# The last norm and the down-projection of a hybrid decoder layer: ScalarE square root and VectorE reciprocal for GpSimd's power, and two PSUM banks for one

## The diff under test

The down-projection accumulates columns 0 to 255 in bank 6 and columns 256 to 511 in bank 4, with products 256 columns wide for those 512 wide, and the last panel's column pieces each signal on their own. ScalarE squares the two halves one after the other, each with the factor 1/sqrt(D) inside; `pair` adds both sums and an epsilon, put in by a product ahead of the last panels, in PSUM. ScalarE takes the square root from there, VectorE the reciprocal. VectorE multiplies each half by the gain as soon as it is squared; the scaling by the reciprocal is then done by VectorE for the first half and by ScalarE for the second, each followed by its output DMA. A square root of a constant is put in on ScalarE after the copy of the gain, ahead of the four squares of the MLP.

```diff
@@ state columns and banks @@
-                        ("sum_a", 4), ("inv_a", 4), ("ss1", 2), ("rs1", 1), ("ss2", 2), ("rs2", 1)):
+                        ("sum_a", 4), ("inv_a", 4), ("ss1", 2), ("rs1", 1), ("ss2", 4), ("eps2", 2), ("rs2", 1), ("root", 1)):
...
+        DOWN = [bank(6, 0, HALF // 2), bank(4, 0, HALF // 2)]
...
+        down_done = sem("down_done")
+        raised, out_scaled, eps_set = sem("raised"), sem("out_scaled"), sem("eps_set")
...
@@ -423,7 +427,6 @@
             rsqrt(st["rs_kv"], kvrs_step)
             rsqrt(st["rs_q"], cqrs_step)
             rsqrt(st["rs1"], rs1_step)
-            rsqrt(st["rs2"], rs2_step)
 
         @block.tensor
         def _(pe):
@@ -445,17 +448,38 @@
                 if 3 in ks:
                     ins.then_inc(panel_used, 1)
 
-            def last_dense(acc, n, act_of):
+            def down_part(act, w, c, stop):
+
+                for half in range(2):
+                    ins = pe.matmul(DOWN[c][TOK * half:TOK * half + TOK, :], act, w[:, half, :], start=False, stop=stop)
+                return ins
+
+            def down_dense(name, act_of):
+
+                w = panel(name).rearrange("p (k f n) -> p k f n", k=4, f=2)
+                for k in range(4):
+                    if k == 2:
+                        pe.wait_ge(*arrived_too(PANEL_AT[name]))
+                    for c, cols in enumerate(LAST_COLS):
+                        ins = down_part(act_of(k), w[:, k, :, cols], c, False)
+                ins.then_inc(panel_used, 1)
+
+            def last_dense(n, act_of):
 
                 final = n == len(PANELS) - 1
                 for piece, (lo, hi, parts) in enumerate(PIECES[final]):
                     pe.wait_ge(last_in[final][piece], 16)
                     w = slot_of(PANELS[n])[:, lo:hi].rearrange("p (k f n) -> p k f n", k=len(parts), f=2)
                     for at, (k, cols) in enumerate(parts):
-                        for half in range(2):
-                            ins = pe.matmul(acc[TOK * half:TOK * half + TOK, cols], act_of(k), w[:, at, half, :],
-                                            start=False, stop=final and cols == LAST_COLS[-1])
-                ins.then_inc(panel_used, 1)
+                        if cols == WHOLE:
+                            for c, part in enumerate(LAST_COLS):
+                                ins = down_part(act_of(k), w[:, at, :, part], c, False)
+                        else:
+                            c = LAST_COLS.index(cols)
+                            ins = down_part(act_of(k), w[:, at, :, :], c, True)
+                            ins.then_inc(down_done, 1)
+                if not final:
+                    ins.then_inc(panel_used, 1)
 
             def mm3(dst, l_hi, l_lo, r_hi, r_lo, first, last):
 
@@ -834,13 +858,14 @@
                 pe.wait_ge(ut_done, i + 1)
                 at = slice(TOK * j, TOK * j + TOK)
                 if i < 3:
-                    dense(bank(6), ("w_down", 2 * i + j), lambda k: uT[i][:, k, at], False, False)
+                    down_dense(("w_down", 2 * i + j), lambda k: uT[i][:, k, at])
                 else:
-                    last_dense(bank(6), len(PANELS) - 2 + j, lambda k: uT[i][:, k, at])
+                    last_dense(len(PANELS) - 2 + j, lambda k: uT[i][:, k, at])
 
             up(0)
 
-            pe.matmul(bank(6), ident, x1, start=True, stop=False)
+            for c, cols in enumerate(LAST_COLS):
+                pe.matmul(DOWN[c], ident, x1[:, cols], start=True, stop=False)
             up(1)
             turn_up(0)
             down(0, 0)
@@ -854,10 +879,14 @@
             down(2, 0)
             turn_up(3)
             down(2, 1)
+            pe.wait_ge(eps_set, 1)
+            pe.matmul(bank(7, 8, 10), pair, st["eps2"], start=True, stop=False)
             down(3, 0)
             down(3, 1)
-            pe.wait_ge(sq2_done, 1)
-            pe.matmul(bank(7, 8, 10), pair, st["ss2"], start=True, stop=True).then_inc(half2_ready, 1)
+            for c in range(2):
+                pe.wait_ge(sq2_done, c + 1)
+                last = pe.matmul(bank(7, 8, 10), pair, st["ss2"][:, 2 * c:2 * c + 2], start=False, stop=c == 1)
+            last.then_inc(half2_ready, 1)
 
         @block.scalar
         def _(act):
@@ -1014,19 +1043,29 @@
             act.activation(junk, x1, ACT.Square, accum_out=st["ss1"][:, 0:1]).then_inc(sq1_done, 1)
             act.wait_ge(fg_ready, 1)
             act.activation(fgain, bank(1), ACT.Copy).then_inc(fg_done, 1)
+            act.activation(st["root"], ones[:, 0:1], ACT.Sqrt).then_inc(fg_done, 1)
             for i in range(4):
                 act.wait_ge(ut_ready, i + 1)
                 act.activation(uT[i].rearrange("p c n -> p (c n)"), bank(2 + i % 2), ACT.Square).then_inc(ut_done, 1)
-            act.wait_ge(*whole(("w_down", 7)))
             act.wait_ge(sq1_done, 1)
-            act.activation(junk, bank(6), ACT.Square, accum_out=st["ss2"][:, 0:1]).then_inc(sq2_done, 1)
-            act.wait_ge(out_ready, 2)
+            for c, cols in enumerate(LAST_COLS):
+                act.wait_ge(down_done, c + 1)
+                act.activation(junk[:, cols], DOWN[c], ACT.Square, scale=D ** -0.5,
+                               accum_out=st["ss2"][:, 2 * c:2 * c + 1]).then_inc(sq2_done, 1)
+            act.wait_ge(half2_ready, 1)
+            act.wait_ge(fg_done, 2)
+            act.activation(st["root"], bank(7, 8, 9), ACT.Sqrt).then_inc(rs2_step, 1)
+            act.wait_ge(raised, 2)
+            act.wait_ge(rs2_step, 2)
+            act.activation(out_sb[:, HALF // 2:], y[:, HALF // 2:], ACT.Copy, scale=st["rs2"]).then_inc(out_scaled, 1)
+            act.wait_ge(out_scaled, 1)
             act.dma_start(a["out"][:, HALF // 2:], out_sb[:, HALF // 2:]).then_inc(out_done, 16)
 
         @block.vector
         def _(dve):
             dve.memset(st["ss1"], 0.0)
             dve.memset(st["ss2"], 0.0)
+            dve.memset(st["eps2"], EPS / 2).then_inc(eps_set, 1)
             dve.memset(st["ss_q"], 0.0)
 
             def mean(dst, src, width, step):
@@ -1312,14 +1351,15 @@
                     dve.wait_ge(ut_ready, i - 1)
                 dve.tensor_scalar(u[i % 2], bank(i % 2), 0.0, st["rs1"], ALU.max, ALU.mult).then_inc(relu_done, 1)
 
-            dve.wait_ge(half2_ready, 1)
-            mean(st["rs2"], bank(7, 8, 9), D, rs2_step)
+            dve.wait_ge(fg_done, 1)
+            for c, cols in enumerate(LAST_COLS):
+                dve.wait_ge(sq2_done, c + 1)
+                dve.tensor_tensor(y[:, cols], DOWN[c], fgain[:, cols], ALU.mult).then_inc(raised, 1)
+            dve.wait_ge(rs2_step, 1)
+            dve.reciprocal(st["rs2"], st["root"]).then_inc(rs2_step, 1)
             dve.wait_ge(rs2_step, 2)
-            dve.wait_ge(fg_done, 1)
-            for n in range(2):
-                at = slice(256 * n, 256 * n + 256)
-                dve.scalar_tensor_tensor(out_sb[:, at], bank(6)[:, at], st["rs2"], fgain[:, at],
-                                         ALU.mult, ALU.mult).then_inc(out_ready, 1)
+            dve.wait_ge(raised, 2)
+            dve.tensor_scalar(out_sb[:, 0:HALF // 2], y[:, 0:HALF // 2], st["rs2"], None, ALU.mult).then_inc(out_ready, 1)
 
 
 def tables(core):
```

## What the kernel has to compute

```python
def rms_norm(x, g):
    x32 = x.astype(jnp.float32)
    y = x32 * lax.rsqrt(jnp.mean(x32 * x32, axis=-1, keepdims=True) + EPS)
    return y.astype(x.dtype) * g
...
    # one layer (DEPTH = 1): D_MODEL = 1024, SEQ = 512, D_FF = 4096, all float32
    x = x + y @ w_out[l]                       # y: three gated attention branches
    h = rms_norm(x, mlp_norm[l])
    x = x + jnp.square(jax.nn.relu(h @ w_up[l])) @ w_down[l]
    return rms_norm(x, final_norm)
```

## Baseline

| what | before |
|---|---|
| median of 3 runs | 228.94 us |
| profiled execution, its own time | 228.28 us |
| span of its slowest core (spans of the 8 cores) | 226.5 us (223.3 to 226.5) |
| TensorE / VectorE / ScalarE / GpSimd busy | 95% / 32% / 25% / 3% |
| DMA share in 190 to 200, 200 to 210, 210 to 219, 219 to 227 us | 1.00, 0.98, 0.97, 0.12 |
| granted TensorE clock in the same stretches | 1.00, 1.00, 1.00, 0.88 |
| chain that ended last, 184.45 to 219.41 us | DMA of w_up, w_down, w_last, one after the other |
| products 128 columns wide on 64 tokens (L584) | 32 records in 2.33 us, 61.40 to 63.73 us |
| products 512 columns wide on 64 tokens right after (L442) | 16 records in 4.38 us, from 63.55 us |
| reciprocal of one column on VectorE (L1264) | 162 ns |

### One profiled run, no edit

The page is one execution under the profiler, slowest core; times in us unless marked ns, Lnnn a source line. Parts: engine busy times, 40 slices in busy tenths (PEclk is TensorE's granted clock), DMA queues, the critical chain, the costliest instruction groups (busy, mean ns, idle before and its releaser), DMA issues.

```text
span 226.5 us, 2583 instructions; the slowest of 8 cores (223.3 to 226.5 us)
## 1 busy us (share of the span) xinstructions
PE 215.2 (95%) x1063; PEld 115.6 (51%) x1063; DVE 72.9 (32%) x136; ACT 56.3 (25%) x112; POOL 7.5 (3%) x15
## 2 busy tenths in 40 slices
PE   7989999999999999999999999799998999999981
PEld 7679988999933347345645333223322333333320
DVE  0379589942546115925171200202001001001001
ACT  2568498800401111524142111102001010010101
POOL 2000100011021000000000000000000000000000
PEclk9969888876888886788888888888888899999997
DMA  4999999999999999999999996999999999999971
GB/s 131 314 307 317 350 334 350 347 354 330 350 349 330 341 336 341 344 350 353 333 347 333 325 344 239 337 289 343 324 328 359 353 344 341 350 346 352 340 256 46
DMA packets 9493, 72.82 MB, mean 321 GB/s; under 512 B 1240, under 2 KB 1657, under 8 KB 3082
## 3 DMA queue, kind: packets, MB, share of 16 engines
q1 hardware_dynamic: 9248, 72.49, 94.2%
q10 hardware_dynamic: 234, 0.17, 0.3%
HBM read 72.40 MB, written 0.26 MB: 321 GB/s over the span
## 4 chain that ended last, share of the span: by engine, by line
PE 67%; DMA 28%; DVE 2%; issue 1%; ACT 1%; SPq 1%; POOLq 0%; DVEq 0%
PE ps L442 29%; DMA ring<-w_down 17%; PE ps L462 7%; PE ps L464 7%; PE ps L463 7%; DMA ring<-w_up 4%; DMA ring<-w_mk_first 4%; DMA ring<-w_last 3%; PE ps L770 2%; PE ps L756 1%; PE ps L646 1%; PE ps L715 1%; PE ps L584 1%; PE ps L456 1%; PE ps L649 1%
## 5 line engine op out<-in xcount | busy, mean ns | idle before, releaser
L442 PE MATMUL ps<-ring,own 128*64 128x512 f32 x128 | 35.6, 705 | 0.0
L442 PE MATMUL ps<-ring,h2T 128*64 128x512 f32 x128 | 31.7, 649 | 0.3 <-issue 0.3
L442 PE MATMUL ps<-ring,uT 128*64 128x512 f32 x96 | 22.9, 630 | 0.7 <-ACT uT L1019 0.7
L442 PEld LDWEIGHTS ps<-ring,h2T 128*64 128x64 f32 x128 | 9.5, 146 | 19.1 <-issue 19.0
L442 PEld LDWEIGHTS ps<-ring,own 128*64 128x64 f32 x128 | 9.5, 155 | 18.9 <-issue 18.8
L1313 DVE TENSOR_SCALAR u<-ps,rs 128x512 f32<-128x512 f32 x4 | 3.0, 749 | 43.9 <-PE ps L442 43.9
L1019 ACT ACTIVATE uT<-ps 128x512 f32<-128x512 f32 x4 | 2.4, 597 | 53.0 <-PE ps L829 53.0
L1045 DVE TENSOR_TENSOR w_lo<-ring,w_hi 128x1024 fp32r<-128x1024 f32 (+1 forms) x12 | 13.4, 1154 | 4.5 <-ACT w_hi L877 4.5
L442 PEld LDWEIGHTS ps<-ring,uT 128*64 128x64 f32 x96 | 7.0, 143 | 14.8 <-issue 13.8
L442 PE MATMUL ps<-ring,oT 128*64 128x512 f32 x48 | 13.3, 704 | 0.5 <-issue 0.5
L877 ACT ACTIVATE w_hi<-ring 128x1024 fp32r<-128x1024 f32 (+1 forms) x12 | 11.5, 998 | 8.3 <-PE ps L464 4.6
(11 more groups left out here) (224 smaller groups left out, 280.4 us busy)
## 6 DMA issues: line engine op xcount, KB each, us to landing
ring<-w_up SPq DMA_DIRECT2D x16, 1024.0 KB, 10.7
ring<-w_down SPq DMA_DIRECT2D x14, 1024.0 KB, 9.2
ring<-w_gate SPq DMA_DIRECT2D x6, 2048.0 KB, 21.7
ring<-w_o SPq DMA_DIRECT2D x3, 2048.0 KB, 25.7
ring<-w_q SPq DMA_DIRECT2D x2, 2048.0 KB, 19.2
ring<-w_out SPq DMA_DIRECT2D x2, 2048.0 KB, 19.0
ring<-w_mv SPq DMA_DIRECT2D x2, 1024.0 KB, 16.0
xT<-xT SPq DMA_DIRECT2D x2, 1024.0 KB, 20.5
```

The costliest lines, as they stand in the source:

```text
L442: ins = pe.matmul(acc[TOK * half:TOK * half + TOK, :], act_of(k), w[:, k, HALF * half:HALF * half + HALF], start=first and k == 0, stop=la ...
```

## Measured

Change in run time: -0.39%.

The kernel after takes 227.99 us, the median of 20 runs (227.14 to 229.82); the kernel before, timed beside it in 20 runs, 229.10 us. The ratio is 0.9961 with a 95% interval of 0.9943 to 0.9978, that is 0.9 us less (0.5 to 1.3).

What follows compares the result with a forecast made beforehand. The weights' DMA sets the pace up to the last panel, then a serial chain on the slowest core; savings of 0.1, 0.45 and 0.45 us sum to about 1.0, giving 227.9 us, range 227.1 to 228.9.

Steps and rivals of the forecast that it cites:

- The narrower products of the down-projection cost nothing: Down-projection: products 256 columns wide were expected not to eat up the waits for the weights' DMA at the end.
- The two squares, 0.1 us saved: After the last product: first half squared during the second's multiplication, second ending near 222.0 instead of 222.14 us, 0.1 saved.
- The product with `pair` stays at 0.4 us: Behind the squares: the product with the pair matrix was claimed to stay, at 0.4 us.
- Square root and reciprocal for mean and power, 0.45 us saved: Pair product to first scaling: 0.91 us falls to 0.45 with root 0.20, reciprocal 0.16 and two handovers; 0.45 saved.
- The scaling on two engines, 0.45 us saved: Final scalings: 0.88 us in a row becomes ScalarE's 256 columns, 0.4 to 0.45, side by side; 0.45 saved.
- The last output lands as long after its issue as before: End of kernel: last output DMA issued near 223.4 instead of 224.39 us, landing as long after as before.
- The way to a slower kernel: ScalarE's tail: two table loads, 1.28 us each, 0.4 hidden, add 2.2, ending at 230.1 us; slower by over 1%: 0.04.

## Afterwards

### Why the prediction was right

The prediction was 227.9 us, about 1.0 us under the kernel before, from a tail that is shorter on every core; measured were 227.99 us and a ratio of 0.9961 (0.9943 to 0.9978), 0.9 us less. **The main cause is shown by the traces: the chain behind the last product, from its end to the issue of the last output DMA, fell from 3.00 to 2.00 us, on all eight cores alike.** It consists of parts that stand in series: with the root alone changed it fell by 0.48 us, and by 0.47 where the other parts had been changed already. Point by point:

- **The narrower products of the down-projection cost nothing: right for the products themselves.** The prediction took it from products of 128 columns earlier in the kernel. At full clock 16 records of 256 columns took 1.95 us where 8 of 512 take 1.94; at a granted clock of 0.81 the kernel after took as long for 64 of them as the kernel before for 32 of 512, both 8.63 us. The weights' DMA still set the start of the last pieces.
- **The two squares, 0.1 us saved: too little; it was 0.22.** The step that was off is that ScalarE, with both halves to square at some 0.5 us each, would be a little late for the second one. It wasn't: on all eight cores it began the second square 0.04 to 0.05 us after the last product, as soon as it had begun the whole one before (0.05 to 0.06), so the first half cost nothing. What stood behind the last product was one square of 256 columns, 384 ns, for one of 512, 597 ns. With the two banks and squares alone the chain was 2.78 us.
- **The product with `pair` stays at 0.4 us: right.** It took 0.43 us before and 0.44 after.
- **Square root and reciprocal for mean and power, 0.45 us saved: right.** That stretch fell from 0.93 to 0.44 us. With the root alone changed the chain was 2.52 us; with the power put back into the kernel after it was 2.47 us, against 2.00 without.
- **The scaling on two engines, 0.45 us saved: too much; it was 0.31.** The term that was mis-sized is ScalarE's half, put at 0.4 to 0.45 us and measured at 508 ns; besides, it began 0.06 us behind VectorE's half (224.39 against 224.33 us on the slowest core), which the sum left out. The 383 ns that the estimate began from are those of a copy from PSUM with a constant factor. This one reads SBUF and has a column of factors, one value per partition, and the profile before had a copy of just that form, at 495 ns (rows below).
- **The last output lands as long after its issue as before: nearly.** From the issue to the end of the span passed 2.18 us before and 2.26 after, means of eight cores, so some 0.08 us go back. The two output DMAs are now issued 0.21 us apart (224.71 and 224.92 us) where it was 0.39. The other runs go with that: 2.25 to 2.29 us in the three that issue them 0.22 us apart, 2.19 to 2.22 in the three that issue them 0.39 apart; but these also differ in which engine scales the second half, so the reason isn't shown.
- **The way to a slower kernel, two table loads of 1.28 us in the tail since square and square root don't share a table: it didn't come about.** The early root moves the load ahead of the MLP, and the squares run with the square root's table, as no load follows. Even without the early root there is one load in the tail and not two, and the chain is 2.83 us: 0.83 of the 1.00 us would have been lost. The Trainium skill, "ScalarE: Activation LUTs", section "Table sets: the hidden batching unit", says that a square root after an exponential needs a load of its own; the trace agrees, with two loads after and one before.

The rows of the kernel before that price the scaling (ScalarE by shape: busy us, mean ns, idle before):

```profile
L886 ACT ACTIVATE m_hi<-gm 128x256 fp32r<-128x256 f32 x8 | 3.4, 495 | 1.4 <-DMA gm<-gm 1.4
L926 ACT ACTIVATE vm<-ps,rs_m 128x512 f32<-128x512 f32 x2 | 1.2, 671 | 0.0
L979 ACT ACTIVATE pT_mem<-ps 128x512 f32<-128x512 f32 x1 | 0.6, 599 | 0.1
L1014 ACT ACTIVATE junk<-x 128x512 f32<-128x512 f32 x1 | 0.6, 631 | 9.0 <-DVE x L1299 9.0
L1022 ACT ACTIVATE junk<-ps 128x512 f32<-128x512 f32 x1 | 0.6, 597 | 11.0 <-PE ps L456 11.0
```

The first is a copy from SBUF with a column of factors (the column isn't named in the row). Between copies from PSUM the column costs 72 ns (671 against 599), between squares the source in SBUF 34 (631 against 597); the two make up most of the 125 ns between 383 and 508.

And the rows of TensorE at a granted clock of 0.81, core 0 of before and core 6 of after:

```profile
174.99 8.63 PE L442 MATMUL ps<-ring,uT 128*64 128x512 f32 x32 [0.69 <-ACT uT L1019]
...
162.38 8.63 PE L454 MATMUL ps<-ring,uT 128*64 128x256 f32 x64 [0.69 <-ACT uT L1049]
```

The sum was right since the errors, 0.12 us too little, 0.14 too much and 0.08 not seen, nearly cancel: 0.92 us in place of 1.0. That part is luck. (Three times on the old chain were read 0.01 to 0.03 us late, 221.42, 222.14 and 222.58 for 221.39, 222.13 and 222.56; no term hangs on it.)

What the traces don't settle is whether all of that reaches the time. Cores at a lower clock are worth as much as the change: on one chip runs of the kernel before with some cores at a mean granted clock of about 0.85 took 228.20 us, those with every core above 0.94 took 227.30. With the two banks and squares alone the ratio was 0.9954 (0.9935 to 0.9974), more than the 0.22 us of its chain; but there half of the compared runs of before, and none of the changed kernel, had such cores. Among runs with every core above 0.94 the difference was 0.08 us, 227.22 against 227.30. The 0.9 us of the first comparison can't be freed of this: in 19 of the 20 runs of after some cores were at 0.86 to 0.91, and of the runs of before the clocks are known for the profiled one alone, with six cores at 0.84 to 0.86.

Timed once more on another chip, where every compared run of the two had all its cores above 0.94, the kernel after had a ratio of 0.9974 (0.9951 to 0.9997), 0.6 us less. The root alone had 0.9994 (0.9967 to 1.0020). Both intervals hold what the chain gives (0.9956 and 0.9979), both middles lie on the small side of it. The mean span of the cores was 0.61 us lower for the kernel after (some 0.4 to 0.85), which falls short of the 0.92. So there about two thirds of the gain is seen in the time, and a few tenths seem to be lost ahead of the chain. Why is open: the narrower products are no slower, as shown above, and there is no trace of the kernel before from that chip.

### What to carry to other kernels

When a stream of weights sets the pace, the chain behind its last product is a part that shorter small steps shorten on every core, here from 3.00 to 2.00 us: count what stands between the last product and the last output, and move work off it (a gain multiplied in early, a sum begun on the first half, a table loaded ahead). Price such a chain from rows of the very form of instruction, the kind of factor included, and measure it from event to event in the trace, since a change of 1 us in 229 is blurred in the times by which cores have the lower clock (227.30 us with none, 228.20 with some, for one kernel on one chip). Then time it too, with runs of like clocks: here these showed some 0.6 us of the 1.0.

### What the runs showed of the hardware

- A table load hides behind a wait. In the kernel without the early root it began 0.02 us after the last square's sum had been read (219.61 us against 219.40 + 0.19), before the pair product that the root waits for was ready, and the root began 0.01 us after it ended, so that 1.28 us cost 0.83. The Trainium skill, "ScalarE: Activation LUTs", section "What ACT_TABLE_LOAD costs", gives 1283 ns for the load and some 1380 ns more for a drain; the traces agree on the first to the nanosecond (1283 for both loads of the kernel after), and show no drain here.
- ScalarE took 508 ns to scale 256 columns in SBUF by a column of factors, and 384 ns to square as many in PSUM with a constant factor; in the kernel before a column of factors cost 72 ns more than a constant one (671 against 599 ns, 512 columns from PSUM), a source in SBUF 34 ns more than one in PSUM (631 against 597). VectorE took 0.35 us for its half in SBUF.
- Reading a square's sum hides in part behind the square itself: in the run with the two banks alone it began 0.28 us after the square's start (220.08 against 219.80), the square took 0.38, and the next square began as it ended (220.18).
- Products of 256 columns on 64 tokens ran at the same rate per column as those of 512, at a granted clock of 1.00 (1.95 us for 16, 1.94 for 8) and of 0.81 (8.63 us for 64 and for 32).
- Why the halves lie in two banks can't be read from these traces. The Trainium skill, "PSUM — Partial Sum Buffer", section "PSUM bank collisions raise a hardware error", says that two engines that touch one bank in the same 32 partitions at the same time collide, different columns or not, so that ScalarE could not safely square one half while TensorE adds to the other in the same bank; no run here shows it.
